# The down matrices of a mixture of experts are loaded by ScalarE instead of SyncE

## The chip, the cores and the metric

The kernel runs on one core of a Trainium2 chip. The metric is the device time of one execution in microseconds (us), lower is better. Times inside an execution come from one profiled execution and count from the start of its span.

## What is computed

One step of a hybrid decoder layer, in float32, for 1,024 prompt tokens and 8 new tokens (1,032 in all, of width 1,024): an input projection, a short gated convolution, latent attention, a merge with an output projection and a norm. Then comes the part that matters here, a mixture of 32 experts, each token going to two of them:

```python
def run_block(args):
    e, toks, w = args
    xb = x_pad[toks]
    h = jax.nn.silu(xb @ w_gate[e]) * (xb @ w_up[e])
    return (h @ w_down[e]) * w[:, None].astype(xb.dtype)
```

`w_gate[e]` and `w_up[e]` are 1024 x 512, `w_down[e]` is 512 x 1024: three matrices of 2 MB for every expert, 192 MB in all, each used once. A token's two results are added to its row, and a last norm follows.

## The kernel before

The kernel is written by hand in five instruction streams, one for each engine (SyncE "SP", GpSimd "POOL", TensorE "PE", ScalarE "ACT", VectorE "DVE"), which meet at semaphores. Each stream runs in its written order, and a wait holds up all that stands behind it. A DMA issued by an engine goes to that engine's own queue. All queues are worked by the core's 16 DMA engines; in the profile q1 is SP's, q10 is ACT's and q0 is POOL's.

**The expert loop.** `for n in range(NE)` goes over the 32 experts in an order found on the chip: the router's counts rank the experts by their number of tokens, and `RANK[n]`, a fixed list (L434), says which rank is worked off as number n. `order` holds which expert has which rank. By rank an expert has up to 128 rows ("full", ranks 0 to 9), 96 (`three`, 10 to 19), 64 (20 to 29) or 32 (`low`, 30 and 31). The order mixes the sizes in threes; 25 and 27 are of the 96-row kind, and the last two are the 32-row ones.

In turn n TensorE runs `gate_up(n)` (L1383: the gate and up matmuls; a full expert at L1333, halves of 64 rows at L1338 and L1339, the 32-row part at L1346), then `rows_in(n + 1)` (it turns the next expert's gathered rows, L1328), `down_proj(n - 1)` (L1359, L1365, L1371), and `turn_hidden` of n (L1353). `gate_up` waits for the landing of both its matrices, `down_proj` for that of its one.

**The weights.** They pass through a ring of ten slots of 2 MB in SBUF (`ring_at`, `RING` = 10). Matrix j = 3n + m (m = 0 gate, 1 up, 2 down) goes to slot j % 10 and may be loaded when the matmul that used that slot last is done. That is the wait in `load_matrix`:

```python
def load_matrix(j, e):
    if j >= RING:
        n, m = divmod(j - RING, 3)
        sp.wait_ge((g_done, u_done, d_done)[m], n + 1)
    sp.dma_start(ring(j), matrix(j % 3, e)).then_inc(we_ld[j % RING], 16)
```

So the gate matrix of expert n waits for the down matmul of expert n - 4, its up matrix for the gate matmul of expert n - 3, its down matrix for the up matmul of expert n - 3. In TensorE's order the first of these three comes last. SP therefore stands at the gate matrix until `down_proj(n - 4)` is done, which is in turn n - 3, and then issues gate, up and down of expert n within a microsecond, right ahead of the start of turn n - 2. Every matrix is one DMA of 128 partitions by 16 KB. SP reads the expert's number with a register load (`value_load`) ahead of each expert's three loads. The nine matrices of the first three experts are loaded ahead of the loop.

**ScalarE's part of turn n:** the sigmoid of the gate product (L1650, L1681), half the copy of the next expert's turned rows (`rows_left`, L1646), half of the scaled output rows of expert n - 1 (`down_out`, L1667, L1669), and the copy of the turned hidden rows (`hidden_turned`, L1653). VectorE has the other halves (L2225, L2229 scale the output rows). ScalarE issues no DMA within the loop.

**POOL's part:** it gathers the rows of expert e by an indirect DMA (L803) once the rows of expert e - 2 have been turned, and adds the output rows of expert e - 4 to `sums` in DRAM by another (L808). An add is issued only when the one before it has landed. After the loop SP loads the sums back for the last norm.

Of the kernel before, what the change touches and what calls it, by code (L numbers as in the profile page):

```python
# [13 lines left out]
I32 = mybir.dt.int32  # L14
# [4 lines left out]
ds = bass.ds  # L19

P = 128
# [20 lines left out]
NE = NG * EG  # L42
# [43 lines left out]
def build(nc, a):  # L86
    ctx = ExitStack()
    with ctx:
        def sem(name):
            return ctx.enter_context(nc.semaphore(name))  # L90
# [5 lines left out]
        def at(off, *shape):  # L96
            n = int(np.prod(shape))
            v = arena[:, off:off + n]
            if len(shape) == 2:
                v = v.rearrange("p (a b) -> p a b", b=shape[1])  # L100
            if len(shape) == 3:
                v = v.rearrange("p (a b c) -> p a b c", b=shape[1], c=shape[2])
            return v
# [190 lines left out]
        order = z(NE)  # L294
# [80 lines left out]
        we_ld = [sem(f"we_ld{i}") for i in range(6)] + wgate_ld  # L375
        WE_BASE = [0] * 6 + [16 * (NH // 2 + KD // 2)] * 4
        ord_dve = sem("ord_dve")
# [3 lines left out]
        g_done, u_done, gs_act, gm_dve, hu_dve = sem("g_done"), sem("u_done"), sem("gs_act"), sem("gm_dve"), sem("hu_dve")  # L381
# [52 lines left out]
        RANK = [next(kinds["h"])] + list(range(FIXED)) + [next(kinds[c]) for c in "hfmhfmhfmhmhfmhfmhfmhfmhmfmqq"]  # L434
        assert sorted(RANK) == list(range(NE))
        def main(n):
            return P if full(n) else P // 2

        RING = len(ring_at)
# [3 lines left out]
        def full(n):  # L443
            return RANK[n] < FULL

        def three(n):
            return FULL <= RANK[n] < MID

        def room(n):
            return P if full(n) else 3 * P // 4 if three(n) else P // 4 if low(n) else P // 2  # L450

        def low(n):
            return RANK[n] >= LOW

        def rest(n):
            return low(n) or three(n)

        def rest_at(n):
            return P // 2 if three(n) else 0

        def ring(j):
            v = at(ring_at[j % RING], MAT)
            return v.rearrange("p (k n) -> p k n", n=D if j % 3 == 2 else FE)
# [55 lines left out]
        def _(sp):  # L519
# [136 lines left out]
# [6 lines that stand above are left out]
# [17 lines left out]
            def expert_at(n):  # L679
                return sp.value_load(order[0:1, RANK[n]:RANK[n] + 1].bitcast(I32), min_val=0, max_val=NE - 1)  # L680

            e = expert_at(0)
# [3 lines left out]
            load_matrix(2, e)  # L686
            for n in range(3, NE):
                e = expert_at(n)
                for m in range(3):
                    load_matrix(3 * n + m, e)  # L690
            sp.wait_ge(d_done, NE - 2)
            sp.dma_start(ln2g, a["ln2_g"][0].partition_broadcast(P)).then_inc(ln1_ld, 16)
# [1 line left out]
            with sp.If(sp.value_load(ov_on[0:1, 0:1].bitcast(I32), min_val=0, max_val=1)):  # L694
                with sp.Fori(0, NOVER) as o:
                    on = sp.value_load(ov_on[0:1, ds(o, 1)].bitcast(I32), min_val=0, max_val=1)
                    with sp.If(on):
                        e = sp.value_load(ov_e[0:1, ds(o, 1)].bitcast(I32), min_val=0, max_val=NE - 1)
# [756 lines left out]
        def _(act):  # L1455
# [188 lines left out]
            def rows_turned(par, banks, rows=P):  # L1644
                for n in banks:
                    ins = nc.scalar.copy(xgT[:, par, 4 * n:4 * n + 4, 0:rows], psum[:, n, :].rearrange("p (k n) -> p k n", n=P)[:, :, 0:rows])  # L1646
                return ins

            def gate_sig(rows=P):
                return nc.scalar.activation(sig[0:rows], psum[0:rows, 2, :], ACT.Sigmoid)  # L1650

            def hidden_turned(par, rows=P):
                return nc.scalar.copy(hhT[:, par, :, 0:rows], psum[:, 4, :].rearrange("p (k n) -> p k n", n=P)[:, :, 0:rows])  # L1653
# [4 lines left out]
            def down_out(n):  # L1658

                act.wait_ge(d_done, n + 1)  # L1660
                if n >= 2:
                    act.wait_ge(rows_out, 16 * (n - 1))
                r, c = main(n), RANK[n]
                if rest(n):
                    lo = rest_at(n)
                    for q in (2, 3):
                        ins = nc.scalar.activation(yo[lo:lo + 32, n % 2, q * CL:(q + 1) * CL], psum[32 * q:32 * q + 32, 5, 0:CL], ACT.Copy, scale=w_rest[32 * q:32 * q + 32, c:c + 1])  # L1667
                if not low(n):
                    ins = nc.scalar.activation(yo[0:r, n % 2, 0:512], psum[0:r, 5, :], ACT.Copy, scale=w_slot[0:r, c:c + 1])  # L1669
                ins.then_inc(y_act, 1)  # L1670

            def rows_left(n):
                act.wait_ge(te_done, n + 1)
                rows_turned(n % 2, (0,), room(n)).then_inc(te_act, 1)

            rows_left(0)
            for n in range(NE):
                act.wait_ge(g_done, n + 1)
                act.wait_ge(gm_dve, n)
                if rest(n):  # L1680
                    ins = nc.scalar.activation(sig_x[0:64], psum[0:64, 3, 0:CL], ACT.Sigmoid)  # L1681
                if not low(n):
                    ins = gate_sig(main(n))
                ins.then_inc(gs_act, 1)
                if n + 1 < NE:
                    rows_left(n + 1)
                if n == 1:
                    act.wait_ge(ws_dve, 2)
                if n:
                    down_out(n - 1)  # L1690
                act.wait_ge(th_done, n + 1)
                hidden_turned(n % 2, room(n)).then_inc(th_act, 1)
            down_out(NE - 1)
            with act.If(act.value_load(ov_on[0:1, 0:1].bitcast(I32), min_val=0, max_val=1)):
                with act.Fori(0, NOVER) as o:
# [623 lines left out]
```

## Time and profile before

| | |
|---|---|
| median of 3 runs | 1763.99 us (1763.55 to 1767.71) |
| the profiled execution's own time | 1763.56 us |
| its span | 1761.8 us |
| TensorE busy | 1696.6 us, 96% of the span |
| VectorE, ScalarE, GpSimd busy | 536.6, 356.5, 162.8 us |
| moved by DMA | 335.47 MB |
| q1 (SP), q0 (POOL), q10 (ACT): share of 16 engines over the span | 41.3%, 10.4%, 0.6% |
| chain that ended last | PE 91%, DMA 4%, DVE 2% |
| granted TensorE clock, mean | 0.980 |

The span runs from the first to the last instruction; the execution's own time also holds what lies around it. The expert loop takes from about 1172 to 1720 us of it. Busy time of TensorE is modelled from its instructions, so a busy TensorE isn't one at its peak. The time to landing of a DMA goes from its issue to the moment its semaphore is full, so it holds the time in which it stands behind others.

### The profile page before, as it was taken

Reading aid. Unit: us, or ns where it says so; the run is one execution under the profiler, and the core shown is the slowest. Engines: PE = TensorE matmul, PEld = TensorE weight load, DVE = VectorE, ACT = ScalarE, POOL = GpSimd, SP = SyncE. Lnnn points to the kernel's source line nnn. Section 1 sums busy time; section 2 is a strip of 40 time slices with the busy share of each in tenths; the row PEclk is TensorE's granted clock in tenths of the full one; section 3 lists DMA queues with packets and bytes.
Section 4 is the critical chain, followed back from the end, with each engine's and each line's share of the span. In section 5 each row is a group of like instructions: output and inputs, shape, how many; then the busy total and the mean of one; then the engine's idle time right before and its main releaser. Section 6 shows DMA issues by size and latency. Waiting matters only on the chain.

```text
span 1761.8 us, 21779 instructions
## 1 busy us (share of the span) xinstructions
PE 1696.6 (96%) x9101; PEld 978.2 (56%) x9102; DVE 536.6 (30%) x1080; ACT 356.5 (20%) x690; POOL 162.8 (9%) x169
## 2 busy tenths in 40 slices
PE   8999999999999999999999999999999999999990
PEld 5556666666667666666666555554444444444440
DVE  1434242423422323232312354541112122221125
ACT  1122322223232122222121111101111111111115
POOL 1000000000001422111000000001111111111110
PEclk9999999999999999999999999989999999999995
DMA  7101111030115444443253432297999999999975
GB/s 211 48 24 40 49 36 49 25 83 26 61 49 141 165 168 155 163 132 108 79 189 108 167 146 84 102 375 281 384 375 387 385 395 388 385 393 391 383 288 200
DMA packets 103347, 335.47 MB, mean 190 GB/s; under 512 B 24346, under 2 KB 68450, under 8 KB 86868
## 3 DMA queue, kind: packets, MB, share of 16 engines
q1 hardware_dynamic: 88516, 274.11, 41.3%
q0 software_dynamic: 13568, 55.78, 10.4%
q10 hardware_dynamic: 1168, 4.23, 0.6%
q8 instruction: 71, 1.16, 0.3%
q14 instruction: 24, 0.20, 0.0%
HBM read 306.84 MB, written 34.45 MB: 194 GB/s over the span
## 4 chain that ended last, share of the span: by engine, by line
PE 91%; DMA 4%; DVE 2%; issue 1%; ACT 1%; SPq 0%; POOL 0%; DVEq 0%; POOLq 0%; ACTq 0%
PE psum L954 13%; PE psum L1064 10%; PE psum L1333 8%; PE psum L1338 7%; PE psum L1216 6%; PE psum L1230 5%; PE psum L1365 4%; PE psum L1359 4%; PE psum L991 4%; PE psum L879 3%; PE psum L1101 3%; PE psum L964 2%; DMA arena<-in_w_up 2%; PE psum L1009 2%; PE psum L1346 2%; PE psum L998 2%
## 5 line engine op out<-in xcount | busy, mean ns | idle before, releaser
L954 PE MATMUL psum<-arena 128*128 128x344 f32 x768 | 244.9, 456 | 0.0
L1064 PE MATMUL psum<-arena 128*128 128x344 f32 x576 | 182.3, 458 | 0.0
L954 PEld LDWEIGHTS psum<-arena 128*128 128x128 f32 x768 | 138.0, 190 | 63.8 <-issue 8.5
L1338 PE MATMUL psum<-arena 128*64 128x512 f32 x320 | 141.6, 595 | 0.7 <-ACT arena L1646 0.7
L1339 PE MATMUL psum<-arena 128*64 128x512 f32 x320 | 141.6, 595 | 0.0
L1333 PE MATMUL psum<-arena 128*128 128x512 f32 x320 | 139.8, 595 | 0.2 <-DVE arena L2215 0.2
L1064 PEld LDWEIGHTS psum<-arena 128*128 128x128 f32 x576 | 103.2, 190 | 53.0 <-issue 11.2
L1216 PE MATMUL psum<-arena 128*128 128x344 f32 x384 | 113.8, 460 | 1.1 <-ACT arena L1616 1.1
L1333 PEld LDWEIGHTS psum<-arena 128*128 128x128 f32 x320 | 60.0, 190 | 72.6 <-issue 72.1
L1230 PE MATMUL psum<-arena 128*128 128x512 f32 x224 | 99.2, 595 | 0.0
L1216 PEld LDWEIGHTS psum<-arena 128*128 128x128 f32 x384 | 74.3, 194 | 40.5 <-issue 3.4
L773 POOL DMA_INDIRECT arena<-in_cache_ckv,arena x32 | 30.3, 947 | 651.2 <-DVE arena L1821 481.6
L1338 PEld LDWEIGHTS psum<-arena 128*64 128x64 f32 x320 | 42.2, 137 | 85.3 <-issue 84.4
L1902 DVE COPY arena<-psum 128x512 f32<-128x512 f32 x64 | 44.3, 692 | 111.7 <-PE psum L1101 111.3
L1365 PE MATMUL psum<-arena 128*64 128x512 f32 x320 | 73.1, 598 | 0.0
L991 PE MATMUL psum<-arena 96*128 96x512 f32 (+3 forms) x192 | 72.2, 488 | 0.0
L1359 PE MATMUL psum<-arena 128*128 128x512 f32 x160 | 71.2, 598 | 0.0
L1806 DVE TENSOR_TENSOR psum<-psum,arena 128x128 f32<-128x128 f32 x64 | 19.1, 299 | 163.1 <-PE psum L991 163.1
L1230 PEld LDWEIGHTS psum<-arena 128*128 128x128 f32 x224 | 41.5, 190 | 47.4 <-issue 47.3
L1570 ACT COPY arena<-psum 128x512 f32<-128x512 f32 x64 | 37.5, 585 | 145.1 <-PE psum L1101 145.1
L1101 PE MATMUL psum<-arena 128*128 128x128 f32 x512 | 66.4, 273 | 0.0
L808 POOL DMA_INDIRECT sums<-arena x32 | 47.7, 1492 | 189.3 <-ACT arena L1669 88.4
(358 smaller groups left out, 2063.6 us busy)
## 6 DMA issues: line engine op xcount, KB each, us to landing
arena<-in_w_gate SPq DMA_DIRECT2D x32, 2048.0 KB, 18.9
arena<-in_w_up SPq DMA_DIRECT2D x32, 2048.0 KB, 25.9
arena<-in_w_down SPq DMA_DIRECT2D x32, 2048.0 KB, 31.4
arena<-in_w_in SPq DMA_DIRECT2D x33, 512.0 KB, 4.7
gates<-arena SPq DMA_DIRECT2D x16, 516.0 KB, 5.2
arena<-gates SPq DMA_DIRECT2D x16, 516.0 KB, 5.2
arena<-in_x_prompt SPq DMA_DIRECT2D x16, 512.0 KB, 4.4
arena<-in_w_o SPq DMA_DIRECT2D x1, 4096.0 KB, 17.8
```

Of the source, the lines that this page charges most:

```text
L879: ins = mm(psum[0:m, 3 * s + b, 0:SP3], wring[:, slot, k, 0:m], xT[:, k, b * SP3:(b + 1) * SP3], start=(k == 0), stop=(k == KD - 1))
L954: ins = mm(out, wring[:, s, k, :], xT[:, k, b * SP3:(b + 1) * SP3], start=(k == 0), stop=(k == KD - 1))
L991: ins = mm(psum[:, 2 * hh + b // 512, 0:w], qT[0:QK, hh, i * P:(i + 1) * P], kT[0:QK, hh, b:b + w], start=True, stop=True)
L1064: ins = mm(psum[:, FB + t, 0:SP3], wring[:, u, k, :], xT[:, k, t * SP3:(t + 1) * SP3], start=(k == 0), stop=(k == KD - 1))
L1101: ins = nc.tensor.transpose(psum[:, c, r * P:(r + 1) * P], kn[par][:, G, r0 + r, c * P:(c + 1) * P], ident)
L1216: ins = mm(psum[:, 3 * g + t, 0:SP3], wring[:, 2 * par + g, k, :], src[:, k, t * SP3:(t + 1) * SP3], start=(k == 0), stop=(k == 3))
L1230: ins = mm(psum[:, 2 * (n % 2) + c, :], mT[:, k, t * P:(t + 1) * P], wo_sb[:, k, c * 512:(c + 1) * 512], start=(k == 0), stop=(k == KD - 1))
L1333: ins = mm(psum[:, bank, :], xgT[:, xpar, k, :], w[:, k, :], start=(k == 0), stop=(k == KD - 1))
L1338: g = mm(psum[0:64, 2, :], xgT[:, xpar, k, 0:64], wg[:, k, :], start=(k == 0), stop=(k == KD - 1))
L1339: u = mm(psum[64:P, 3, :], xgT[:, xpar, k, 0:64], wu[:, k, :], start=(k == 0), stop=(k == KD - 1))
L1359: ins = mm(psum[:, 5 + n, :], hhT[:, par, k, :], w[:, k, n * 512:(n + 1) * 512], start=(k == 0), stop=(k == 3))
L1365: ins = mm(psum[64 * n:64 * n + 64, 5 + n, :], hhT[:, par, k, 0:64], w[:, k, n * 512:(n + 1) * 512], start=(k == 0), stop=(k == 3))
```

## The change

The down matrices of experts 3 to 31 are no longer issued by SP but by ScalarE, on its own queue. ScalarE reads the expert's number itself and makes the same wait for the slot; it does so at the end of turn n for expert n + 3, behind `hidden_turned`. Gate and up matrices, the slots, and the nine matrices of the first three experts stay as they were. The counts of the semaphores are the same.

```diff
--- before.py
+++ after.py
@@ -686,7 +686,7 @@
             load_matrix(2, e)
             for n in range(3, NE):
                 e = expert_at(n)
-                for m in range(3):
+                for m in range(2):
                     load_matrix(3 * n + m, e)
             sp.wait_ge(d_done, NE - 2)
@@ -1674,6 +1674,15 @@
             rows_left(0)
+            act.wait_ge(ord_dve, 1)
+
+            def load_down(n):
+
+                j = 3 * n + 2
+                e = act.value_load(order[0:1, RANK[n]:RANK[n] + 1].bitcast(I32), min_val=0, max_val=NE - 1)
+                act.wait_ge(u_done, n - 2)
+                act.dma_start(ring(j), a["w_down"][0, ds(e, 1)].rearrange("o (p k) n -> p (o k) n", p=P)).then_inc(we_ld[j % RING], 16)
+
             for n in range(NE):
                 act.wait_ge(g_done, n + 1)
@@ -1690,6 +1699,8 @@
                     down_out(n - 1)
                 act.wait_ge(th_done, n + 1)
                 hidden_turned(n % 2, room(n)).then_inc(th_act, 1)
+                if n + 3 < NE:
+                    load_down(n + 3)
             down_out(NE - 1)
```

## Rows read from the trace of the kernel before

**Rows 1.** Profile page, DMA issues: engine, op, count, KB each, us to landing

```profile
arena<-in_w_gate SPq DMA_DIRECT2D x32, 2048.0 KB, 18.9
arena<-in_w_up SPq DMA_DIRECT2D x32, 2048.0 KB, 25.9
arena<-in_w_down SPq DMA_DIRECT2D x32, 2048.0 KB, 31.4
```

**Rows 2.** Windows: stretch, length, busy by engine; clock, DMA share, GB/s last

```profile
core 0: us, PE busy (x) PEld busy (x) DVE busy (x) ACT busy (x) POOL busy (x), PEclk, DMA share, GB/s
1300.00:1400.00 100.00, 100.00 (x598) 44.52 (x596) 19.97 (x34) 14.61 (x29) 14.94 (x12) 1.00 1.01 390
...
1641.00:1700.00 59.00, 58.48 (x339) 26.22 (x340) 10.55 (x20) 6.93 (x15) 4.78 (x4) 0.94 0.95 379
```

**Rows 3.** Waits of TensorE, 1182 to 1700 us: total, times, longest

```profile
PE psum L1346 <- DMA arena<-in_w_up: 5.3, 2, 4.4
```

**Rows 4.** Timeline of TensorE at experts 25 and 27: start, us, instruction, idle before

```profile
1603.76 3.66 PE L1346 MATMUL psum<-arena 128*32 128x256 f32 x64 [0.90 <-DMA arena<-in_w_up]
...
1641.52 6.59 PE L1346 MATMUL psum<-arena 128*32 128x256 f32 x64 [4.40 <-DMA arena<-in_w_up]
```

**Rows 5.** Timeline, SP's issues of d(0) and g(3)

```profile
1170.15 0.33 SPq L661 DMA_DIRECT2D arena<-in_w_down  x1
...
1171.60 0.34 SPq L661 DMA_DIRECT2D arena<-in_w_gate  x1
```

**Rows 6.** Timeline of ScalarE at the end of turn 24

```profile
1602.90 0.58 ACT L1653 COPY arena<-psum 128x512 f32<-128x512 f32 x1
1614.47 0.38 ACT L1681 ACTIVATE arena<-psum 64x256 f32<-64x256 f32 x1 [10.99 <-PE psum L1338]
```

**Rows 7.** Tile views of single issues: u(25), u(27), d(27), g(28), u(28), d(31)

```profile
L661 SPq DMA_DIRECT2D arena<-in_w_up x1: 375/375/375, 1569.8 to 1569.8; - x1
...
DMA to landing us min/median/max: 33.7/33.7/33.7
...
L661 SPq DMA_DIRECT2D arena<-in_w_up x1: 375/375/375, 1602.8 to 1602.8; - x1
...
DMA to landing us min/median/max: 38.5/38.5/38.5
...
L661 SPq DMA_DIRECT2D arena<-in_w_down x1: 379/379/379, 1603.3 to 1603.3; - x1
...
DMA to landing us min/median/max: 44.3/44.3/44.3
...
L661 SPq DMA_DIRECT2D arena<-in_w_gate x1: 332/332/332, 1622.7 to 1622.7; - x1
...
DMA to landing us min/median/max: 30.4/30.4/30.4
...
L661 SPq DMA_DIRECT2D arena<-in_w_up x1: 354/354/354, 1623.2 to 1623.2; - x1
...
DMA to landing us min/median/max: 34.8/34.8/34.8
...
L661 SPq DMA_DIRECT2D arena<-in_w_down x1: 379/379/379, 1681.6 to 1681.6; - x1
...
DMA to landing us min/median/max: 31.4/31.4/31.4
```

**Rows 8.** Tile view of h_rows, 1190 to 1700 us: the gathers of the expert loop

```profile
DMA to landing us min/median/max: 4.1/10.7/12.0
```

**Rows 9.** Timelines of VectorE and POOL at the last experts

```profile
1699.92 0.75 DVE L2229 TENSOR_SCALAR arena<-psum,arena 128x512 f32<-128x512 f32 x1 [4.17 <-PE psum L1359]
...
1711.38 0.75 DVE L2229 TENSOR_SCALAR arena<-psum,arena 64x512 f32<-64x512 f32 x1
...
1701.58 1.58 POOL L808 DMA_INDIRECT sums<-arena  x1 [16.95 <-DVE arena L2229]
1714.16 1.44 POOL L808 DMA_INDIRECT sums<-arena  x1 [11.00 <-DMA sums<-arena]
1720.66 1.33 POOL L808 DMA_INDIRECT sums<-arena  x1 [5.07 <-DMA sums<-arena]
```

## The prediction

> **What bounds the kernel now.** Experts are numbered 0 to 31 in the order in which they are worked off; g(n), u(n) and d(n) are the gate, up and down matrix of expert n, and the stream is g(0), u(0), d(0), g(1) and so on, so that u(27) is its matrix number 83. I read the page first, for the three loads in its DMA part: from issue to landing 18.9, 25.9 and 31.4 us [rows 1]. The reader is to see that these grow by some 6 us a matrix though all three are issued within a microsecond: they stand behind each other in one line. Then the windows [rows 2]: in the expert loop TensorE is busy without a gap (100.00 of 100 us), and at the same time the 16 DMA engines are taken for 1.01 of the time, at 390 GB/s. Two resources are level, and the question is which one is late, and where. The waits say it [rows 3]: between 1182 and 1700 us TensorE waits for a DMA twice, 5.3 us in all. By the timeline [rows 4] that is 0.90 us for u(25) and 4.40 us for u(27), after which the first 64 matmuls of expert 27 take 6.59 us instead of 3.66: 2.9 us more, at a granted clock that is 0.94 of full over 1641 to 1700 us against 1.00 before [rows 2]. So the loop has no slack to give: its latest load is already late.
>
> **What is removed and added.** 29 down loads (n = 3 to 31) leave SP's queue for ScalarE's. On SP that is 29 issues of about 0.4 us and 29 waits that came right behind those of the gate and the up matrix; SP does nothing else in the loop, so this counts 0. On ScalarE it adds 29 register loads and 29 issues, each behind the copy of the turned hidden rows. SP needed 1.45 us from one issue to the next over such a register load [rows 5], so at most 1.45 + 0.38, or 1.8 us an expert. After that copy ScalarE idles: 10.99 us ahead of the next sigmoid in the row shown [rows 6]. So 0 on the path; with that cover gone it would be 29 x 1.8 = 52 us. The wait for the up matmul that goes with the load adds nothing, since the copy itself comes behind the same expert's up matmul. Queued behind the new instructions are the next expert's sigmoid and, through it, VectorE; both still have some 9 us. POOL's instructions are not touched. d(27) would be issued at the end of the copy plus some 1.1 us, 1603.48 + 1.1 = 1604.6, against 1603.3 [rows 6, 7]: 1.3 us later, on a transfer that now takes 44.3 us to land. Nothing.
>
> The Trainium skill (DMA: Bandwidth & Descriptors, Issuing engines are not separate DMA queues) says that DMAs of several issuing engines run on the same 16 DMA engines and that this saves the sequencer's issue time alone. By it the sum would end here, at 0; that is rival (b).
>
> **What moves: the order of service.** This is the whole effect. SP's queue now holds gate and up matrices alone, and a down matrix waits only behind down matrices. d(n) is issued about when g(n) and u(n) are, two experts ahead of the gate matmul that needs those, and at that time some 30 us of work stand in SP's queue [rows 7]. While both queues hold work I let them share the engines half and half. A down matrix then takes two matrix times, 12 us, and is through before the next is issued. So when u(27) is served, d(0) to d(28) have been served too: 56 gate and up matrices and 29 down matrices make 85, not 83. Two matrices have gone ahead that TensorE needs one and two experts later.
>
> The price of two places stands in the landings [rows 7]; issue plus time to landing gives 1603.5 us for u(25), 1641.3 for number 83, 1647.6 for 84, 1653.1 for 85, 1658.0 for 86. Number 85 is 11.8 us behind number 83. If d(29), issued about when TensorE comes to expert 27, gets whole turns too, it is number 86: 16.7 us. If SP's queue keeps more than its half and only d(27) gets ahead, it is number 84: 6.3 us. I take 11.8, because d(28) is issued a whole expert ahead of that moment and needs 12 us.
>
> The same two places delay the earlier up matrices, u(25) by 2 x 6.3 us (37.8 us over the six from it to u(27)), so TensorE will wait several times from about the middle of the loop on. These waits aren't added to the sum: what counts is how late the latest load is, and that stays u(27), since the stream runs faster behind it (5.5 and 4.9 us for the last two above). One loss to the lower clock, 2.9 us, was there before, and one may stand behind the last binding wait now: no difference.
>
 A third queue would lengthen a gather by another 5.4 us to 16 us, hidden by the two experts between its issue and its use.
>
> **The tail.** After the loop, the row adds of the last experts run one behind the other on POOL. The add of expert 29 was issued at 1714.16 us, after 11.0 us in which POOL waited for the add before it, which ran beside the last weights (d(31) landed at 1713.0 [rows 7]). Its rows were ready at 1711.38 + 0.75 = 1712.1, and from ready to issue the add before needed 1701.58 - 1700.67 = 0.9 us [rows 9]; so 1714.16 - 1712.1 - 0.9 = 1.1 us were lost there. With the loop 11.8 us later the weights are through (same bytes, engines never idle), the adds only follow their rows, and the 1.1 us come back.
>
> **Sum.** 11.8 - 1.1 = +10.7 us on the profiled execution's 1763.6 (a span of 1761.8 and 1.8 around it): 1774.3. The runs' median is 0.4 above that execution; I say 1774. Bounds of the same case: 6.3 - 1.1 = +5.2 (1769) and 16.7 - 1.1 + 2.9 = +18.5 (1782).
>
> **Rivals.**
> (a) Faster, by a higher rate. If two queues let the engines carry more, the two waits and the slow clock go: 5.3 + 2.9 = 8.2 us, 1755.4. The place is the loop from 1300 us on, and the point a rate 3.5% up: over the 341 us to the landing of u(27) the displacement's 11.8 us are 3.5%; the full gain needs (11.8 + 5.3)/341 = 5%, 410 GB/s. For it: 390 and 379 GB/s stand in rows 2, so the rate isn't fixed. Against it: a share of 1.01 leaves no gap to fill. Chance 0.10.
> (b) No change: the engines take loads in the order of issue whichever queue they stand in. Then d(n) is 1.3 us later in the old order: 1764. Against it: gathers land after 10.7 us while some 30 us of weights stand ahead of them. For it: no row shows two queues of large loads at once. Chance 0.17.
> (c) Slower by more: the row adds. Beside the weights one took 1714.16 - 1701.58 = 12.6 us from issue to issue, with little beside it 1720.66 - 1714.16 = 6.5 [rows 9]. A third queue adds another 6.1 us for the share x of time in which both weight queues are full; a mean expert takes (1623.2 - 1569.8 - 0.9)/3 = 17.5 us [rows 4, 7], so POOL's chain of adds binds from x = 0.80 on, and gathers, scaled rows and TensorE then queue behind it. At x = 1 it costs 1.2 us for 29 experts, 35 us: 1799. Against it: a down matrix is 12 us in flight per 17.5, x = 0.69. Chance 0.07.
> (d) The forecast: 0.66.
>
> **Numbers.** A measurement of this kernel tells some 0.3%, 5.3 us, from no change. Slower: 0.66 + 0.07, less 0.03 for the low end of (d): 0.70. Same: 0.17 + 0.03 = 0.20. Faster: 0.10. The range of 1762 to 1783 takes in (b) and the bounds of (d); (a) and (c) are left out, 0.17.
>
> **What would show it.** Right: down loads that land some 12 us after their issue instead of 31.4, gate and up loads later than 18.9 and 25.9 us; waits of TensorE for gate and up matrices from the middle of the loop on, some 17 us in all, with dips of the clock; a rate that stays at 390 GB/s; gathers of a longer median; expert 27 begun near 1653 us and not at 1641.5. Wrong: down loads that still land after 30 us (then (b)); a rate of 400 GB/s and more (then (a)); POOL waiting for its own adds within the loop (then (c)).

## The result, and the profile after

| | before | changed |
|---|---|---|
| median | 1763.77 us (4 runs) | 1773.38 us (4 runs, 1770.28 to 1776.17) |
| ratio | | 1.005, 95% interval 1.0027 to 1.0073 |
| profiled execution, its span | 1763.56, 1761.8 us | 1770.28, 1768.5 us |

Forecast were 1774 us and "slower" at 0.70. A later set of 6 runs of the changed kernel gave 1773.08 us and a ratio of 1.0051 (1.0033 to 1.0069). The profiled execution is the quickest of the first four, so the 6.7 us that it lost are the low side of some 9. Its DMA issues, from the page:

```profile
arena<-in_w_gate SPq DMA_DIRECT2D x32, 2048.0 KB, 23.1
arena<-in_w_up SPq DMA_DIRECT2D x32, 2048.0 KB, 32.9
arena<-in_w_down ACTq DMA_DIRECT2D x29, 2048.0 KB, 15.7
```

Beside [rows 1], down loads land after 15.7 us instead of 31.4, gate loads 4 and up loads 7 us later. The window from 1300 to 1400 us shows a rate nearly as it was, 385 GB/s for 390 [rows 2], with the DMA engines just as full:

```profile
1300.00:1400.00 100.00, 100.00 (x553) 44.23 (x555) 19.56 (x34) 14.39 (x29) 15.11 (x12) 1.00 1.01 385
```

TensorE's waits from 1182 to 1712 us:

```profile
PE psum L1346 <- DMA arena<-in_w_up: 6.6, 2, 4.0
PE psum L1353 <- DVE arena L2220: 2.3, 1, 2.3
PE psum L1338 <- DMA arena<-in_w_up: 2.0, 1, 2.0
```

It waits for up matrices three times (experts 14, 16 and 25), 8.6 us in all against 5.3 [rows 3], and there is a wait of 2.3 us for VectorE in turn 0. The timeline of TensorE where experts 16, 25 and 27 begin:

```profile
1454.67 1.46 PE L1346 MATMUL psum<-arena 128*32 128x256 f32 x9 [4.04 <-DMA arena<-in_w_up]
...
1617.21 1.08 PE L1346 MATMUL psum<-arena 128*32 128x256 f32 x8 [2.56 <-DMA arena<-in_w_up]
...
1652.09 2.15 PE L1346 MATMUL psum<-arena 128*32 128x256 f32 x36
```

Expert 27 begins at 1652.09 instead of 1641.52 us [rows 4], with no wait of its own: the waits have come earlier, and the lateness is carried to it. The up matrix of expert 25, by its tile view:

```profile
L661 SPq DMA_DIRECT2D arena<-in_w_up x1: 375/375/375, 1581.6 to 1581.6; - x1
...
DMA to landing us min/median/max: 35.4/35.4/35.4
```

It landed at 1617.0 us, 13.5 later than before [rows 7]. I laid the starts of the turns side by side. The changed kernel is 2.8 us late at turn 2, still 2.8 at turn 13, 9.0 at turn 16, 13.4 at turn 25, 10.6 at turn 27 (no slow clock follows here) and 7.6 from turn 28 on.

What about u(27), the load that the forecast hung on? Its landing is the moment at which the last of the 16 counts of its semaphore comes in the trace: 1648.1 us, 6.8 later than the 1641.3 of before and 4.0 before expert 27 begins. In the second profile of the changed kernel (e9) it is 1651.7 us, 10.4 later, and expert 27 begins at 1655.6, again without a wait. So the load that TensorE last waits for is u(25) here, and no longer u(27).

The first 2.8 us are no matter of order. 1.3 of them come from ScalarE; its timeline in turn 0, changed kernel:

```profile
1171.53 0.37 ACT L1646 COPY arena<-psum 128x256 f32<-128x256 f32 x1 [28.07 <-PE psum L1328]
1179.54 1.28 ACT L1650 ACT_TABLE_LOAD   x1 [7.64 <-PE psum L1338]
1180.83 0.59 ACT L1650 ACTIVATE arena<-psum 64x512 f32<-64x512 f32 x1
```

and in the kernel before:

```profile
1171.83 0.37 ACT L1646 COPY arena<-psum 128x256 f32<-128x256 f32 x1 [29.71 <-PE psum L1328]
1172.22 1.28 ACT L1650 ACT_TABLE_LOAD   x1
1179.55 0.59 ACT L1650 ACTIVATE arena<-psum 64x512 f32<-64x512 f32 x1 [6.05 <-PE psum L1338]
```

The table load of the first sigmoid was made while ScalarE waited for the first gate matmul; now it is made after that wait, and the sigmoid is 1.28 us later. The trace also holds which semaphores each instruction waits for, and that says why. In my words, with the kernel's names for the semaphores, and with the waiting instruction right ahead of the table load counted to it:

```
before:   L1650 ACT_TABLE_LOAD [waits gm_dve]          L1650 ACTIVATE [waits g_done]
changed:  L1650 ACT_TABLE_LOAD [waits gm_dve,g_done]   L1650 ACTIVATE [waits ord_dve]
```

With a third wait (`ord_dve`, added ahead of the loop), the wait for the gate matmul stands ahead of the table load and no longer behind it.

### The profile page after: what moved, and what is told of

It reads as the page before. It is cut to its first block, busy times and chain, and to the rows that moved or that the text cites. A ratio compares the mean times of both kernels' runs of the same rounds, so it can differ in the third digit from the quotient of the medians.

```text
span 1768.5 us, 21897 instructions
## 1 busy us (share of the span) xinstructions
PE 1698.0 (96%) x9101; PEld 978.8 (55%) x9102; DVE 536.6 (30%) x1080; ACT 356.4 (20%) x690; POOL 163.8 (9%) x169
## 3 DMA queue, kind: packets, MB, share of 16 engines
q0 software_dynamic: 13568, 55.78, 10.4%
## 4 chain that ended last, share of the span: by engine, by line
PE 87%; DMA 8%; DVE 2%; issue 1%; ACT 1%; POOL 0%; SPq 0%; DVEq 0%; POOLq 0%; ACTq 0%
PE psum L954 13%; PE psum L1064 9%; PE psum L1338 7%; PE psum L1216 6%; PE psum L1333 6%; DMA arena<-in_w_up 6%; PE psum L1230 5%; PE psum L1359 4%; PE psum L991 4%; PE psum L1365 3%; PE psum L879 3%; PE psum L1101 3%; PE psum L1346 2%; PE psum L964 2%; PE psum L1009 2%; PE psum L998 2%
## 6 DMA issues: line engine op xcount, KB each, us to landing
arena<-in_w_down ACTq DMA_DIRECT2D x29, 2048.0 KB, 15.7
```

## The experiments

They were timed in three sets, each on a chip of its own and beside the kernel before, which had medians of 1764.17 us (e1 to e4), 1764.34 (e5 to e8) and 1765.66 (e9, e10) there. "Ratio" is against the kernel before of the same set. "Loop" is the time from the first gate matmul of turn 2 to that of turn 31, read from the one profiled execution of each; it leaves out when the loop was entered, which differs by up to 4.6 us between executions. The kernel before has a loop of 1710.9 - 1201.5 = 509.4 us, the changed one 514.2. The loop isn't independent of its entry: a TensorE that starts late waits less for its weights. e7 loads in the order of before, comes to turn 2 7.2 us later than it, waits 3.2 us for its weights instead of 5.3, and has a loop 3.5 us shorter.

| run | what | median us | ratio (95%) | loop us |
|---|---|---|---|---|
| e1_wait_later | changed, wait for the order inside the first load | 1770.20 | 1.0033 (1.0021 to 1.0046) | 515.4 |
| e7_act_reads | ScalarE's new instructions, loads by SP | 1766.74 | 1.0017 (1.0003 to 1.0030) | 505.9 |
| e2_sp_down_first | SP: d(n), g(n), u(n) | 1767.03 | 1.0011 (0.9999 to 1.0022) | 512.2 |
| e3_sp_down_late | SP: g(n), u(n), d(n-1) | 1766.72 | 1.0009 (0.9996 to 1.0021) | 507.6 |
| e5_sp_late_from14 | as e3, from expert 14 on | 1762.12 | 0.9991 (0.9977 to 1.0004) | 501.0 |
| e4_act_lead1 | as e1, d one turn ahead | 1775.05 | 1.0059 (1.0041 to 1.0077) | 514.8 |
| e10_act_two_from14 | as e1, d two turns ahead from 14 on | 1766.31 | 1.0013 (1.0000 to 1.0027) | 509.2 |
| e6_act_late_from14 | as e1, d one turn ahead from 14 on | 1766.49 | 1.0014 (1.0000 to 1.0028) | 506.5 |
| e8_sp_two_ahead | SP: d(n), g(n-1), u(n-1) from 14 on | 1794.77 | 1.0182 (1.0159 to 1.0204) | 538.6 |
| e9_after_again | the changed kernel | 1773.08 | 1.0051 (1.0033 to 1.0069) | 515.6 |

### ScalarE's side: e1, e7, e9

```diff
             rows_left(0)
-            act.wait_ge(ord_dve, 1)
-
-            def load_down(n):
+
+            def load_down(n, first=3):
 
                 j = 3 * n + 2
+                if n == first:
+                    act.wait_ge(ord_dve, 1)
```

> The changed kernel, with ScalarE's wait for the experts' order moved from ahead of the loop into its first load. Theory A (the changed profile): the extra wait had pushed the table load of the first sigmoid (1.28 us) behind the wait for the first gate matmul, and a dip of the clock followed, so turn 2 began 2.8 us later than before; with the wait moved, turn 2 begins where it does in the kernel before and the median is 1.5 to 3 us below the changed kernel's 1773.4, at about 1771. Rival: the 2.8 us are made up by the load waits later on (a later TensorE waits less), and the time stays at 1773.

e7 leaves the changed kernel's wait where it is, takes the `dma_start` out of `load_down` and gives SP its `range(3)` back:

> ScalarE reads the expert's number and waits exactly as in the changed kernel, with the wait for the order ahead of its loop, but SP issues all loads as before. Theory: only the table load of the first sigmoid is late, 1.3 us: 1765, the same within what is measured. Rival F (ScalarE's register loads hold up the sigmoids): 5 us or more, 1769 and up.

> The changed kernel once more, with more runs than the four that the result rests on. Theory D: 1772 to 1774, some 2 us above e1_wait_later (1770.2), which differs by the late table load alone, and 8 to 10 above the kernel before. Rival: the four runs were high by chance, and it is the same as e1.

In e1 the table load is back in its place:

```profile
1172.25 1.28 ACT L1650 ACT_TABLE_LOAD   x1
1179.58 0.59 ACT L1650 ACTIVATE arena<-psum 64x512 f32<-64x512 f32 x1 [6.05 <-PE psum L1338]
```

and in e7, with no load on ScalarE's queue, it is late just as in the changed kernel:

```profile
1182.67 1.28 ACT L1650 ACT_TABLE_LOAD   x1 [7.38 <-PE psum L1338]
1183.96 0.59 ACT L1650 ACTIVATE arena<-psum 64x512 f32<-64x512 f32 x1
```

There are two ways to isolate the late table load. e7 is 2.4 us above the kernel before in the medians, 0.17% or 3.0 us by the ratio (0.0003 to 0.0030 above 1). e9 is 2.9 us above e1, but in another set: against the kernel before of its own set e9 is 7.4 and e1 6.0 us higher, which leaves 1.4, and by the ratios it is 0.18% or 3.2 us, with intervals that overlap. So 2 to 3 us is the likely price, and only e7 sets it apart from nothing, by a little. From turn 0 to turn 2 the kernel before takes 29.0 us, the changed one 31.9, its second set 33.3, e7 33.2. 1.3 of that is the table load. The rest lies in turn 1 and goes with a spell of the lower clock, which stands in other kernels' profiles too: e1, e2, e3 and e8 take 30.7 to 30.8 us with the table load in place. The three executions with a late table load all have such a spell, of the nine others five, so that part is not the change's alone. What is left for the queue is e1's 0.33%, 5.8 us.

### The order in one queue: e2, e3, e5

```diff
                 e = expert_at(n)
-                for m in range(3):
+                if n > 3:
+                    sp.wait_ge(d_done, n - 3)
+                for m in ((2, 0, 1) if n > 3 else range(3)):
                     load_matrix(3 * n + m, e)
```

> The kernel before, all loads on SP's queue, but in the order down, gate, up of one expert, all three issued where they were. Theory A (order of service): the down matrix of the same expert goes ahead of u(n), one place of 6 us; TensorE's waits begin earlier in the loop and the time is 2 to 6 us above the kernel before, about 1767. Rival B (the second hardware queue itself costs, by contention or by its effect on POOL's queue): no second queue here, so 1764.

```diff
-                e = expert_at(n)
-                for m in range(3):
+                before, e = e, expert_at(n)
+                for m in range(2):
                     load_matrix(3 * n + m, e)
+                if n > 3:
+                    load_matrix(3 * (n - 1) + 2, before)
+            load_matrix(3 * (NE - 1) + 2, e)
```

> The kernel before, all loads on SP's queue, but in the order gate(n), up(n), down(n-1), so that u(27) is number 82 of the stream and not 83. Theory A: u(n) lands 6 us earlier, the waits of 0.9 and 4.4 us and the 2.9 us of slow clock are gone, the down matrices still have an expert to spare: about 8 us below the kernel before, 1756. Rival B (only a second queue matters): 1764. Rival C (down matrices become the late ones): TensorE waits at the down matmuls, 1764 or more.

e2 came out as expected, with one queue alone: the loop is 2.8 us longer and the median 2.9 higher, though its interval still takes in no change. e3 didn't: expert 27 still waited 4.1 us for its up matrix, although that was one place nearer.

```profile
PE psum L1349 <- DMA arena<-in_w_up: 4.1, 1, 4.1
```

What it had lost stands in the windows of the early loop, where the engines have time to spare. Before, e3, e4:

```profile
1180.00:1260.00 80.00, 78.77 (x278) 36.33 (x280) 12.94 (x19) 10.10 (x19) 10.09 (x9) 1.00 0.85 326
```

```profile
1180.00:1260.00 80.00, 78.77 (x250) 35.95 (x248) 12.19 (x18) 9.32 (x17) 9.70 (x8) 0.98 0.77 295
```

```profile
1180.00:1260.00 80.00, 78.77 (x258) 35.90 (x255) 12.36 (x19) 9.48 (x18) 9.68 (x8) 1.00 0.73 277
```

The DMA share is 0.85 before and 0.77 in e3: 31 GB/s over 80 us are 2.5 MB, a little over one matrix that wasn't loaded when there was time. From 1300 us on both kernels are full, so e3 stays a matrix behind and gains a place for it: nearly the same landing. Held back only once the queue is deep, the order can act alone. e5 against e3:

```diff
-                for m in range(2):
+                for m in range(2 if n >= 14 else 3):
                     load_matrix(3 * n + m, e)
-                if n > 3:
+                if n > 14:
                     load_matrix(3 * (n - 1) + 2, before)
```

> The kernel before, all on SP's queue, in its own order up to expert 13 and from expert 14 on as gate(n), up(n), down(n-1). e3 had that order from the start and stayed a whole matrix behind in what was loaded, since the DMA engines had time to spare until about 1250 us and the held-back matrix left it unused. Theory D (place in the order and head start both count, 6 us each): from 14 on the queue holds 20 us and more, so nothing is lost, u(27) is one place nearer and lands 6 us earlier: the waits at experts 25 and 27 go, some 5 to 8 us below the kernel before, 1756 to 1759. Rival E (places don't matter, TensorE is bound by something else): 1764.

```profile
1500.00:1600.00 100.00, 100.00 (x533) 43.92 (x530) 19.11 (x32) 14.86 (x29) 14.06 (x11) 1.00 1.00 388
1600.00:1700.00 100.00, 100.00 (x657) 45.11 (x656) 20.58 (x36) 15.23 (x31) 13.93 (x11) 1.00 1.00 392
```

In these 200 us TensorE has no gap and no dip of its clock; u(27) landed at 1637.7 us, 3.6 earlier than before, and the loop is 8.4 us shorter, near the 5.3 + 2.9 that stood to be saved. The median is only 2.2 us lower, and its interval goes from 4.1 us lower to 0.7 higher: that the order pays in the whole kernel is not shown. Two things lie between. This execution entered the loop late (turn 2 at 1205.6 us against 1201.5), which by itself makes a loop shorter, as in e7. And part of the gain is given back behind the loop; POOL's row adds in e5:

```profile
1697.28 1.58 POOL L811 DMA_INDIRECT sums<-arena  x1 [16.94 <-DVE arena L2232]
1711.18 1.44 POOL L811 DMA_INDIRECT sums<-arena  x1 [12.32 <-DMA sums<-arena]
1720.25 1.33 POOL L811 DMA_INDIRECT sums<-arena  x1 [7.63 <-DMA sums<-arena]
```

Two of them now run beside the last weights, 13.9 and 9.1 us from issue to issue against 12.6 and 6.5 before [rows 9]. Turn 31 began 4.3 us earlier than before and the span ended 1.0 us earlier, so 3.3 us went there. The adds aren't all of it: d(30) and d(31) are now the last loads of the stream, and TensorE waits for both.

```profile
1712.05 1.94 PE L1374 MATMUL psum<-arena 128*32 128x256 f32 x32 [1.81 <-DMA arena<-in_w_down]
1713.91 0.66 PE L1356 MATMUL psum<-arena 32*128 32x32 f32 x4
1717.57 3.52 PE L1374 MATMUL psum<-arena 128*32 128x256 f32 x32 [2.99 <-DMA arena<-in_w_down]
```

Its last down matmul ends at 1721.1 us, 1.5 later than before, so quicker adds alone would not have brought the 3.3 us back.

### The lead of the second queue: e4, e10, e6

```diff
-                if n + 3 < NE:
-                    load_down(n + 3)
+                if 3 <= n + 1 < NE:
+                    load_down(n + 1)
```

> As e1_wait_later, but ScalarE issues the down matrix of expert n+1 at the end of turn n, not that of n+3. Two queues as in the changed kernel. Theory A: when u(27) is served only d(0) to d(26) have gone ahead of it, as in the kernel before: 1761 to 1766. Rival B (two queues cost by themselves): it stays with e1_wait_later, 1770 or more. Rival C (a load issued one turn ahead is late): waits at the down matmuls, well above 1773.

e4 loses two matrices of head start (277 GB/s in the window above, 3.9 MB less) for the two places that it gains in the order, and ends 4.9 us above e1 in the same set, not 4 to 9 below it as the theory said. With three turns of lead up to expert 13, and then one (e6; e10 has two, `n + 2` in the last two lines):

```diff
-                if n + 3 < NE:
+                if n + 3 < 14:
                     load_down(n + 3)
+                if 14 <= n + 1 < NE:
+                    load_down(n + 1)
```

> Two queues, ScalarE's down loads three turns ahead up to expert 13 as in the changed kernel, one turn ahead from 14 on. e4, one turn ahead from the start, began the saturated stretch two matrices behind. Theory D: the head start is kept and only d(0) to d(26) are ahead of u(27), so nearly as the kernel before; the two queues carry some 1% less (385 against 390 GB/s between 1300 and 1400 us), which is 3 us up to expert 27: 1765 to 1768. Rival B (two queues cost by themselves, whatever the order): as e1, 1770 or more.

> As e6, but ScalarE issues the down matrix two turns ahead from expert 14 on, not one. Theory D: one down matrix more stands ahead of u(27) than in e6 and one less than in e1, so the time lies between their 1766.5 and 1770.2, at about 1768. Rival B (two queues cost by themselves): then e6 was low for another reason, and this is at e1's 1770.

Both are 0.13 to 0.14% above the kernel before where e1 is 0.33%; their loops are 509.2 and 506.5 us against e1's 515.4. So most of the second queue's cost seems to go when down loads are issued later, with two queues still at work. The intervals of e6 and e10 overlap that of e1 (0.21 to 0.46%), so the medians alone leave this open; the turns bear it out, since turn 31 begins 7.7 us later than before in e1, at the same time in e10 and 4.4 earlier in e6. e10 was expected between e6 and e1; it is level with e6, so the second turn of delay buys nothing that these runs can tell.

### Two places in one queue: e8

```diff
-            for n in range(3, NE):
+            for n in range(3, 14):
                 e = expert_at(n)
                 for m in range(3):
                     load_matrix(3 * n + m, e)
+            for n in range(14, NE):
+                before, e = e, expert_at(n)
+                sp.wait_ge(d_done, n - 3)
+                load_matrix(3 * n + 2, e)
+                for m in range(2 if n > 14 else 0):
+                    load_matrix(3 * (n - 1) + m, before)
+            for m in range(2):
+                load_matrix(3 * (NE - 1) + m, e)
```

> One queue (SP's). Up to expert 13 as before; from 14 on the order is down(n), gate(n-1), up(n-1), the gate and up matrices being held back for a turn, so that exactly two down matrices go ahead of u(27), as I took it for the changed kernel. Theory A/D: TensorE waits from expert 15 on, u(27) lands at place 85, and the time is that of e1 or above, 1770 to 1777. Rival B (order is harmless, the second queue is what costs): 1764 to 1767.

It was to be the changed kernel's order without its queue, and it isn't a clean test of that. It costs 30 us, not 6 to 13, because gate and up matrices issued a turn later leave the engines without work; window of e8:

```profile
1500.00:1600.00 100.00, 92.57 (x472) 41.01 (x472) 16.59 (x28) 12.28 (x24) 12.67 (x10) 0.97 0.90 348
```

A share of 0.90 and 348 GB/s against 1.00 and 391 in the same window before: this shows what idle DMA engines cost here, and nothing of places.

## Why the prediction was right, point by point

- **Direction and size** (1774 against 1773.4) were right; the composition was not, so that the total came out within a microsecond is partly luck. Of some 9 us, 2 to 3 are the late table load with what follows it (e7, and e9 less e1), which the prediction had at 0, and about 6 are the loads (e1), which it had at 10.7. One term was too small by 2 to 3 us and the other too large by some 5.
- **ScalarE's additions at 0: wrong.** The step counted 29 register loads and issues behind `hidden_turned`, and those are indeed hidden: e7 has all the register loads and waits, and its loop, 505.9 us, isn't longer; in the changed kernel TensorE waits for nothing of ScalarE's after turn 0. What it passed over is the single wait ahead of the loop, which moved another wait onto the table load.
- **The order of service: right in kind.** Down loads land after 15.7 us, u(25) 13.5 us later (12.6 were worked out). The loops of e2 and e5 show the order at work in one queue, and e10 and e6 point to the second queue's cost going as down loads are issued later.
- **"How late the latest load is, and that stays u(27)": wrong for the changed kernel.** The whole sum stood on u(27) landing 11.8 us later and TensorE waiting for it. It landed 6.8 us later (10.4 in e9), and TensorE waited for it in neither. Expert 27 begins at 1652.1, where 1653 was forecast, because TensorE was itself late by then, from the waits for u(14), u(16) and u(25), the slow clock behind two of them and the late entry: the right time by another way. In e1, without the late table load, the forecast's way does hold:

```profile
1652.18 1.07 PE L1346 MATMUL psum<-arena 128*32 128x256 f32 x16 [2.28 <-DMA arena<-in_w_up]
```

  There u(27) lands 10.6 us later than before, and TensorE waits 2.3 us for it.
- **"One loss to the lower clock, no difference": wrong.** The changed kernel had its long waits at 14, 16 and 25 and none at 27, and so kept the 3.0 us that the kernel before lost inside expert 27. That turned 10.6 into 7.6 at turn 28. The slow clock of its own, behind experts 16 and 25, had cost it 4.2 us by then (9.0 to 11.6 and 13.4 to 15.0); they are part of the 10.6.
- **The waits** came to 8.6 us and not 17. The clock dips behind the first ones made TensorE late enough for the next loads: this is argued, not tested by a run of its own, and e1, whose clock dips once in the loop, fits it with 12.2 us of such waits.
- **The tail's 1.1 us** came back nearly as forecast, 0.9, from turn 31 at +7.6 to the end of the span at +6.7:

```profile
1709.22 1.58 POOL L808 DMA_INDIRECT sums<-arena  x1 [16.94 <-DVE arena L2240]
1720.61 1.44 POOL L808 DMA_INDIRECT sums<-arena  x1 [9.81 <-DVE arena L2240]
```

  The add of expert 29 waits for its rows (DVE) and no longer for the add before it.
- **"Engines never idle"** nearly held for the changed kernel from 1300 us on (a DMA share of 0.98 to 1.01 in each 100 us up to 1700), but the same thought misled the expectations of e3 and e4: from 1180 to 1260 us they are idle 15% of the time in the kernel before, and what isn't loaded then is missing later.
- **Rivals.** (a) a higher rate: the rate fell. (b) the order of issue whatever the queue, the rival that the Trainium skill's sentence on issue time (DMA: Bandwidth & Descriptors, Issuing engines are not separate DMA queues) gave: down loads would still take 30 us to land; they take 15.7, and the kernel is slower, so here the second queue did more than save issue time. (c) POOL's adds: POOL did wait for its own adds in the loop, 88.6 us in ten waits, and gathers took 12.9 us instead of 10.7 in the median [rows 8], yet TensorE waited for neither in the two profiles of the changed kernel.

The Trainium skill (DMA: Bandwidth & Descriptors, Queues, rings and completion order) says that an engine goes round its queues packet by packet. The landings agree: a gate matrix issued into an empty queue landed in 8.1 us before, and a down matrix beside a full SP queue takes about twice that, 15.7.

## What to carry to other kernels

When DMA engines are full, a second queue added no bandwidth here but rewrote the order of service: what was put there overtook much of what stood on the first (15.7 us to landing beside 23 to 33), so put there what is needed first, or issue it later. Count both the place of the critical load in the stream and the head start gathered while the engines have time to spare; trading one for the other gained nothing in e3 and lost in e4. And look at the compiled waits of the instruction that carries an automatic table load whenever a wait is added ahead of it.

## What was not expected of the hardware

- From 1300 to 1400 us, with the engines full and TensorE without a gap, the one-queue kernels other than e8 moved 387 to 390 GB/s (before, e2, e3, e5, e7) and the two-queue ones 382 to 385 (changed, e1, e4, e6, e9, e10): about 1% less. Over the 300 us up to expert 25 this would be 3 us; that it is part of e1's 5.8 us is argued from this row and not shown by a run of its own.
- TensorE's clock: the granted clock of the changed kernel was 1.2 GHz, half of 2.4, for 6.8 us from 1453.2 on, around a wait of 4.0 us, and for 3.4 us from 1617.1 on, behind a wait of 2.6. Behind the wait of 2.0 us at expert 14 it stayed at 2.4. A spell of 1.2 GHz in turn 0 or 1 appears in some executions and not in others, the cause of which stays open.
- How the 5.8 us of e1 divide between order and rate is open too, as is what e6 still has above e5: 4.4 us between their medians. e6 has a wait of 5.2 us for a down matrix at the end, but e5 has 4.8 us of such waits there too, so they don't account for it.
